# Expert weights of a mixture-of-experts block: one DMA queue for all 128 partitions, or two queues with 64 each

### What is the reference?

```python
vals, idx = lax.top_k(logits, TOP_K)
wts = jax.nn.softmax(vals, axis=-1)
gates = jnp.einsum("nk,nke->ne", wts, jax.nn.one_hot(idx, N_EXPERTS, dtype=jnp.float32))

def expert_step(acc, xs):
    wgu, bgu, wd, bd, g = xs
    hgu = tok @ wgu + bgu
    x_glu = jnp.minimum(hgu[:, 0::2], SWIGLU_LIMIT)
    x_lin = jnp.clip(hgu[:, 1::2], -SWIGLU_LIMIT, SWIGLU_LIMIT)
    act = x_glu * jax.nn.sigmoid(SWIGLU_ALPHA * x_glu) * (x_lin + 1.0)
    out = act @ wd + bd
    return acc + g[:, None] * out, None
```

### What does the change do?

For experts 6 to 27 each of the three loads is cut in two by partitions. SyncE issues partitions 0 to 63, ScalarE issues partitions 64 to 127 on its own queue, into the same slots and with the same semaphores. Each load so adds 32 where it added 16, and TensorE waits for twice the count. ScalarE issues the two gate/up halves of expert n + 2 ahead of its operations for expert n, and the down load behind them. All other experts are loaded by SyncE alone, as before.

```diff
+LOWER, UPPER = slice(0, P // 2), slice(P // 2, P)
...
             with sp.Fori(3, NE // 2 - 2) as g:
-                gu_load(1, g * 2, g * 2 + 3)
-                dn_whole(1, g * 2, g * 2 - 2)
-                gu_load(0, g * 2 + 1, g * 2 + 1)
-                dn_whole(0, g * 2 + 1, g * 2 - 1)
+                for s, e, free in ((1, g * 2, g * 2 + 3), (0, g * 2 + 1, g * 2 + 1)):
+                    for j in range(2):
+                        sp.wait_ge(gu_used[s], free + j)
+                        sp.dma_start(gu_half(s, j)[LOWER, :], gu_half_rows(e, j)[LOWER, :]).then_inc(guh_in[s][j], 16)
+                    sp.wait_ge(y_ps, e - 1)
+                    sp.dma_start(dn_slot(s, 0, KD)[LOWER, :], dn_rows(e, 0, KD)[LOWER, :]).then_inc(dw_in[s], 16)
...
+            def expert_and_loads(n, s, free):
+
+                for j in range(2):
+                    act.wait_ge(gu_used[s], free + j)
+                    act.dma_start(gu_half(s, j)[UPPER, :], gu_half_rows(n + 2, j)[UPPER, :]).then_inc(guh_in[s][j], 16)
+                expert(n)
+                act.dma_start(dn_slot(s, 0, KD)[UPPER, :], dn_rows(n + 2, 0, KD)[UPPER, :]).then_inc(dw_in[s], 16)
+
             expert(0)
-            with act.Fori(1, NE - 2) as n:
+            with act.Fori(1, 4) as n:
+                expert(n)
+            with act.Fori(2, NE // 2 - 3) as g:
+                expert_and_loads(g * 2, 1, g * 2 + 5)
+                expert_and_loads(g * 2 + 1, 0, g * 2 + 3)
+            with act.Fori(NE - 6, NE - 2) as n:
                 expert(n)
...
             def two_experts(g, first=None, then=None):
-                expert(g * 2, 1, g - 2, g * 2 - 1, {0: (dw_in[1], (g - 2) * 16)}, halves=True, **(first or {}))
-                expert(g * 2 + 1, 0, g - 1, g * 2, {0: (dw_in[0], (g - 2) * 16)}, halves=True, **(then or {}))
+                expert(g * 2, 1, g * 2 - 4, g * 2 - 1, {0: (dw_in[1], (g - 2) * 32)}, halves=True, **(first or {}))
+                expert(g * 2 + 1, 0, g * 2 - 3, g * 2, {0: (dw_in[0], (g - 2) * 32)}, halves=True, **(then or {}))
...
-                    expert_up(q + NE, 0, q + (NE // 2 - 3), q + (NE - 1), halves=True)
+                    expert_up(q + NE, 0, q + (NE - 8), q + (NE - 1), halves=True)
```

More of the change, by code:

```diff
@@ L425, in dn_load @@
                 sp.dma_start(dn_slot(s, 4, 8), dn_rows(e, 4, 8)).then_inc(dh_in[s][1], 16)
-            def dn_whole(s, e, done):
-                sp.wait_ge(y_ps, done + 1)
-                sp.dma_start(dn_slot(s, 0, KD), dn_rows(e, 0, KD)).then_inc(dw_in[s], 16)
             def dn_piece(s, e, a, b, done):
```

### What does the profiler show before the change?

The page is one execution under the profiler, slowest core; times in us unless marked ns, Lnnn a source line. Parts: engine busy times, 40 slices in busy tenths (PEclk is TensorE's granted clock), DMA queues, the critical chain, the costliest instruction groups (busy, mean ns, idle before and its releaser), DMA issues.

```text
span 1006.5 us, 11636 instructions
## 1 busy us (share of the span) xinstructions
PE 978.3 (97%) x4746; PEld 389.6 (39%) x4746; DVE 236.4 (23%) x625; ACT 162.5 (16%) x310; POOL 45.5 (5%) x89
## 2 busy tenths in 40 slices
PE   9999999999999999999999999999999999999996
PEld 7888433333333333333333333333333333333332
DVE  6986311112211111111111111111111111110121
ACT  5683311111100011111110111010111110100112
POOL 2870000000000000000000000000000000000000
PEclk9999999999999999999999999999999999999999
DMA  9999999999999999999999999999999999999995
GB/s 277 355 399 415 362 388 432 427 429 436 430 431 430 430 433 430 431 432 431 432 430 434 432 431 431 434 432 430 431 434 430 431 434 434 425 426 430 427 421 239
DMA packets 36354, 418.90 MB, mean 416 GB/s; under 512 B 5851, under 2 KB 16363, under 8 KB 19430
## 3 DMA queue, kind: packets, MB, share of 16 engines
q1 hardware_dynamic: 35590, 418.17, 98.9%
q10 hardware_dynamic: 736, 0.34, 0.1%
HBM read 417.45 MB, written 1.05 MB: 416 GB/s over the span
## 4 chain that ended last, share of the span: by engine, by line
PE 85%; DMA 8%; SPq 2%; ACT 2%; DVE 1%; another core or an unknown queue 1%; issue 0%; DVEq 0%; ACTq 0%
PE bank L1444 40%; PE bank L1475 20%; PE bank L1254 6%; PE bank L1418 5%; DMA gu_ring<-in_w_gate_up 5%; PE bank L1366 5%; DMA dn_ring<-in_w_down 3%; PE bank L1360 3%; PE bank L1273 3%; SPq L433 2%; ACT reg L735 2%; PE bank L1465 1%; PE bank L1459 1%; DMA gu_ring<-in_w_in 1%; PE bank L1380 0%
## 5 line engine op out<-in xcount | busy, mean ns | idle before, releaser
L1444 PE MATMUL bank<-gu_ring,reg 128*64 128x512 f32 x2048 | 451.7, 596 | 8.6 <-DMA gu_ring<-in_w_gate_up 8.6
L1444 PEld LDWEIGHTS bank<-gu_ring,reg 128*64 128x64 f32 x2048 | 143.2, 137 | 308.9 <-issue 288.7
L1475 PE MATMUL bank<-dn_ring,reg 128*64 128x512 f32 x1024 | 227.4, 595 | 8.2 <-ACT reg L735 7.5
L1092 DVE TENSOR_SCALAR reg<-bank 128x256 f32<-128x256 f32 x64 | 24.2, 420 | 586.1 <-PE bank L1444 586.1
L1475 PEld LDWEIGHTS bank<-dn_ring,reg 128*64 128x64 f32 x1024 | 70.5, 137 | 144.2 <-issue 124.9
L730 ACT ACTIVATE reg<-reg 128x512 f32<-128x512 f32 x30 | 18.9, 629 | 471.9 <-DVE reg L1092 471.9
L1418 PE MATMUL bank<-reg 64*128 64x512 f32 x256 | 63.9, 616 | 0.9 <-DVE reg L1158 0.9
L1254 PE MATMUL bank<-dn_ring,gu_ring 128*128 128x272 f32 (+1 forms) x256 | 59.0, 390 | 0.5 <-DMA gu_ring<-in_w_in 0.5
L1366 PE MATMUL bank<-xh,reg 128*64 128x512 f32 x248 | 58.5, 592 | 0.0
L737 ACT ACTIVATE reg<-bank 128x512 f32<-128x512 f32 x30 | 17.9, 597 | 215.6 <-PE bank L1475 215.6
L1254 PEld LDWEIGHTS bank<-dn_ring,gu_ring 128*128 128x128 f32 x256 | 48.4, 190 | 9.8 <-DMA gu_ring<-in_w_in 0.8
(11 more groups left out here) (244 smaller groups left out, 425.4 us busy)
## 6 DMA issues: line engine op xcount, KB each, us to landing
gu_ring<-in_w_gate_up SPq DMA_DIRECT2D x46, 4096.0 KB, 31.1
dn_ring<-in_w_down SPq DMA_DIRECT2D x22, 4096.0 KB, 31.0
gu_ring<-in_w_gate_up SPq DMA_DIRECT2D x32, 2048.0 KB, 32.4
dn_ring<-in_w_down SPq DMA_DIRECT2D x12, 2048.0 KB, 15.1
dn_ring<-in_w_down SPq DMA_DIRECT2D x13, 1024.0 KB, 16.3
gu_ring<-in_w_gate_up SPq DMA_DIRECT2D x7, 1024.0 KB, 8.3
gu_ring<-in_w_in SPq DMA_DIRECT2D x6, 1024.0 KB, 12.6
dn_ring<-in_w_out SPq DMA_DIRECT2D x4, 1024.0 KB, 11.3
```

Source lines behind the costliest of these rows:

```text
L1092: ins = V.tensor_scalar(half(xglu, b), glu_v[:, 0], 7.0, None, ALU.min)
L1444: ins = mm(gub[b][64 * h:64 * h + 64, :], xgT[:, j, :], of_half(gu_ring[:, s, j, 1024 * b:1024 * b + 1024], h), start=False, stop=(j == KD ...
L1475: ins = mm(out[64 * h:64 * h + 64, :], a[:, at:at + SLOTS], dn_ring[:, s, k, 512 * h:512 * h + 512], start=(k == 0), stop=(k == KD - 1))
```

### How fast was the old version?

| | |
|---|---|
| median of 3 runs | 1008.0 us (1007.18 to 1009.15) |
| the profiled execution's own time | 1008.27 us |
| its span | 1006.5 us |
| TensorE matmul busy | 978.3 us (97%) |
| ScalarE busy | 162.5 us (16%) |
| DMA queue of SyncE | 418.17 MB, 98.9% of the 16 engines' span |
| HBM read | 417.45 MB, 416 GB/s over the span |

### Faster or slower?

Change in run time: +41.8%.

The changed kernel takes 1432.7 us in the median of four executions, where the kernel before took 1008.2 us in the same comparison. One of the four took 1523.9 us in a slow state, at a lower granted clock; without it the ratio is 1.418, with a 95% interval of 1.414 to 1.423. The profiled execution took 1425.63 us with a span of 1423.8 us, 417.3 us more than the span before.

A forecast was written before the change was run, and what follows sets the result against it. The prediction took DMA bytes to bound the kernel where the change acts. Its terms, 0 + 0 + about 2 us on the kernel before (1008.2 us), gave 1010 us, range 1000 to 1023 us.

The forecast's parts named there:

- Bytes bound the kernel where the change acts: Loads of experts 6 to 27: DMA share 1.00 at 430 to 432 GB/s; 277 MB take 642 us, none removed.
- A second queue has nothing to fill: Split loads: half the bytes move to a second queue on engines without idle time; priced at 0 us.
- The opposite side of the forecast: Split loads: two queues keep 436 instead of 431.5 GB/s, 277 MB take 635 us, 6.6 us less, 1001 us; faster 0.30.
- ScalarE's issues cost nothing: ScalarE's three issues for each expert fall in its idle time, 15.09 us ahead of the sigmoid; priced at 0 us.
- A 64-partition transfer that runs alone may go at half the rate: Split loads: each 2,097 KB half running alone costs 4.9 us more; 1013 to 1018 us, chance 0.35.
- at the seams: Such as expert 6, where ScalarE's empty queue lets upper halves run ahead while SyncE's still holds expert 5; once or twice.
- The weight of 0.35: Chance given to 64-partition transfers alone running at half the rate, for 1013 to 1018 us.
- the addend of 2 us: Lightly weighted cost of halves running alone in the split loads, the last term of 0 + 0 + about 2 us.

### Why was the prediction wrong?

The prediction said 1010 us, within 1000 to 1023; measured were 1432.7 us. The main cause: each transfer of the change writes only partitions 0 to 63 or only 64 to 127, and such transfers are slow whatever queue they are on: alone, 0 to 63 had about half of the rate (207 GB/s, where all 128 partitions had 431). With even partitions on one queue and odd ones on the other, which changes nothing but the partitions, the kernel took 1008.9 us and its 32 KB packets 1.215 us; with the two halves they took 1.83 us in the median and 1.89 us in the mean.

- **"Bytes bound the kernel where the change acts": right, and it made the fault dear.** The DMA share was 1.00 at 431 GB/s before, so every loss of rate goes straight into the time. Loading took 29.1 us for each expert and TensorE's work 27.1 us, so there was no slack that could hide it.
- **"A second queue has nothing to fill": right.** With all 128 partitions cut by columns over both queues the kernel took 1014.9 us, and with even and odd partitions 1008.9 us. The opposite side of the forecast, 436 GB/s and 1001 us through a second queue, appeared in no run.
- **"ScalarE's issues cost nothing": right.** In the changed kernel the sigmoid waits for VectorE after an idle time of 34 us; the issues took about 0.5 us each.
- **A 64-partition transfer that runs alone may go at half the rate, once or twice at the seams, about 2 us on average: this is the step that failed.** The mechanism was right, and so was the price of a half that runs alone: 0 to 63 alone ran at 207 GB/s, and its median packet took 2.1 times as long as with 32 to 95 alone. But the cost was confined to halves that run alone. The two halves side by side on two queues, which is how nearly all the loads of 22 experts run, were priced at nothing without a reason. There the packets of 32 KB took 1.89 us in the mean instead of 1.22, the rate was 265 to 284 GB/s over stretches of 100 us and more from 330 to 1245 us, and the time grew by 424 us instead of 2.
- **Why two halves side by side still lose a third of the rate is open.** The forecast took for granted that it is enough if the two halves fill both sides of partition 64. They did: the trace's packet records name the queue, and SyncE's packets all went to 0 to 63, ScalarE's to 64 to 127. From 520 to 720 us 8.05 packets of the one and 8.01 of the other were under way on average, 9.2 of 16 on the fuller side. If the crowding of a side were all that counts, and 8 packets at once on a side went at full speed, this would cost 7% of the rate; it cost 36%. Packets with about 8 under way on their own side, themselves included, still took 1.81 us. So the crowding of a side doesn't give the size; the rows point to something finer. An estimate from these rows: if each engine shared its path with one other, and the two were on the same side half of the time, a packet would take 1.5 x 1.215 = 1.82 us, near the 1.83 measured. The records don't name a packet's engine, so this is a reading that fits, not something seen.
- **The weight of 0.35 was too low and the addend of 2 us was not a price.** No row of the trace before showed a transfer into half of the partitions, so the term was shrunk to an average of "nothing" and "some microseconds". The term touches all 277 MB of the split loads, on a path without slack, and should have been carried as a factor on their 642 us: at half rate another 642 us. With both halves behind each other on one queue the kernel came close to that, +669 us (1677.5 us).

The Trainium skill, "SBUF — State Buffer", section "Door 1: The DMA port swizzle (why `[64,N]` ≈ `[32,N]`)", states that partitions 0 to 63 reach 8 of the 16 ports, with about 218 GB/s as the limit, and that 64 more switches to the other ports. The runs agree: 207 GB/s for 0 to 63 alone, and packets of 1.21 us for 32 to 95 alone and for every second partition. The Trainium skill's "DMA: Bandwidth & Descriptors", section "Rules for kernel authors", says of transfers to disjoint partition halves that they share the same engines even from two issuers and should be one 128-partition transfer. The trace agrees on the sharing, and shows in addition a loss of 42% in time.

Where the 417 us of the span went, by stretches and at 431.5 GB/s for comparison: from 220 to 1245 us, with the split loads, 281 MB moved in 1025 us where 651 us would do, +374 us. From 1245 to 1305 us, +23 us: 15.8 MB in 60 us, though most of these loads are again for all 128 partitions. Between 1255 and 1285 us their packets of 16 KB took 1.19 us in the median, where such packets took 0.61 us from 1300 us on, though the last split packets had only a fifth of the engines' time; why is open. From 1305 us to the end, +32 us against +11 us in the last 41 us before, since TensorE now still has the last experts to do (106.8 of 119 us busy) when the bytes come fast again. That is 374 + 23 + 21 = 418 us, with 32 - 11 = 21.

TensorE's granted clock fell to 0.82 between 520 and 720 us, so it ran part of the time at 1.2 instead of 2.4 GHz, after waits of up to 7.9 us for weights. It is a consequence, not a cause: the DMA engines were busy all that time (share 1.00).

### What carries over to other kernels?

If a load into SBUF has to be cut over two queues, cut it by every second partition (no loss here) or by columns (0.6%), not into the blocks 0 to 63 and 64 to 127 (+42%). That every transfer covers both sides of partition 64 was the case in both good cuts; that any such cut is good was not tested. Before a second queue is given a share of the loads, look at the DMA share and at the time of one packet: at a share of 1.00 another issuer finds nothing to fill, and if packets get longer while the share stays at 1.00, the engines lose time on each packet and are not short of work. A term for which no row gives a price, on a path without slack, is to be carried as a factor on all the bytes that it touches, not as a few microseconds.

### What was not expected of the hardware?

- Slow transfers slow the good ones that share their queue, and not at once. The block 32 to 95 took 1.213 us for 32 KB alone. In a queue with the pieces 0 to 31 and 96 to 127, a fifth of the packets took under 1.5 us in the first 73 us; after that, up to 720 us, none took under 2 us. The kernel took 1692.5 us where the sum of the parts had been put at 1340 us. That the engines drift apart along their lists of packets, and so meet in ways that a single transfer would not have, would fit this slow loss, but was not tested.
- Two queues with opposite halves are faster than one queue with both, 278 against 212 GB/s and 1432.7 against 1677.5 us. Yet half of the packets on either side, which two queues gave on average (8.05 and 8.01 of 16), is not enough for the full rate: 278 of 432 GB/s.
